# A gated attention block on eight cores: softmax buffers halved, two stream slots more, products with x in three fp32r products

**Trace summary.** One profiled execution on the slowest core, in us unless ns is written; L12 is line 12 of the kernel. 1 busy time (PEld: TensorE's weight loads), 2 busy tenths in 40 slices (PEclk: granted clock), 3 DMA queues, 4 the chain that ended last, 5 costly groups with the idle time before them and its releaser, 6 DMA issues.

```text
span 876.5 us, 7775 instructions; the slowest of 8 cores (867.8 to 876.5 us)
## 1 busy us (share of the span) xinstructions
PE 711.6 (81%) x3398; PEld 348.9 (40%) x3398; DVE 133.8 (15%) x238; ACT 119.5 (14%) x199; POOL 8.4 (1%) x18
## 2 busy tenths in 40 slices
PE   7999999999999999999997666666656666565666
PEld 6785776655445655576332111111111122111111
DVE  3865112210112222411100000000000000000001
ACT  4732111101212332102101000000000000001000
POOL 1000000000000000000000000000000000000000
PEclk8999999999999999999999999999999999999998
DMA  8937999997999999999999999999999999999992
GB/s 280 330 126 251 316 297 336 293 299 234 321 342 338 289 322 338 341 333 323 322 338 341 334 333 338 334 334 338 337 332 338 338 338 338 338 342 333 342 329 80
DMA packets 39569, 274.07 MB, mean 313 GB/s; under 512 B 4643, under 2 KB 4643, under 8 KB 7408
## 3 DMA queue, kind: packets, MB, share of 16 engines
q1 hardware_dynamic: 38304, 269.56, 92.1%
q0 software_dynamic: 1232, 4.01, 2.0%
HBM read 272.98 MB, written 0.58 MB: 312 GB/s over the span
## 4 chain that ended last, share of the span: by engine, by line
PE 52%; DMA 46%; DVE 1%; issue 0%; ACT 0%; SPq 0%; DVEq 0%; ACTq 0%
DMA raw<-in_stream 45%; PE ob L747 17%; PE acc L698 15%; PE acc L895 5%; PE acc L790 4%; PE acc L804 2%; PE ob L777 2%; PE ob L762 2%; PE misc L948 1%; DMA x_t<-in_x_turned 1%; PE ob L882 1%; PE tw L919 1%; PE tw L934 0%; PE tw L859 0%; PE tw L907 0%
## 5 line engine op out<-in xcount | busy, mean ns | idle before, releaser
L747 PE MATMUL ob<-raw,h_t 128*64 128x512 f32 (+1 forms) x768 | 171.5, 572 | 101.6 <-DMA raw<-in_stream 101.6
L747 PEld LDWEIGHTS ob<-raw,h_t 128*64 128x64 f32 x768 | 49.0, 137 | 219.2 <-DMA raw<-in_stream 145.3
L747 PE MATMUL ob<-raw,f_t 128*64 128x512 f32 x352 | 85.5, 605 | 47.8 <-DMA raw<-in_stream 46.6
L747 PE MATMUL ob<-raw,x_own 128*64 128x512 f32 x384 | 87.2, 598 | 0.0
L747 PEld LDWEIGHTS ob<-raw,f_t 128*64 128x64 f32 x352 | 21.4, 136 | 110.7 <-DMA raw<-in_stream 83.1
L698 PE MATMUL acc<-h_hi,w_lo 128*128 128x512 f32 x128 | 51.8, 405 | 5.0 <-DVE h_lo L1207 5.0
L698 PE MATMUL acc<-h_lo,w_hi 128*128 128x512 f32 x128 | 50.6, 395 | 0.0
L698 PE MATMUL acc<-h_hi,w_hi 128*128 128x512 f32 x128 | 50.5, 395 | 0.0
L1429 DVE SCALAR_TENSOR_TENSOR tw_in<-ob,ff_rstd,silu 128x512 f32<-128x512 f32 (+1 forms) x6 | 4.2, 707 | 267.1 <-PE ob L747 267.1
L747 PEld LDWEIGHTS ob<-raw,x_own 128*64 128x64 f32 x384 | 25.6, 136 | 46.6 <-issue 46.4
L1200 DVE TENSOR_TENSOR w_lo<-raw,w_hi 128x1024 fp32r<-128x1024 f32 x24 | 28.7, 1219 | 54.3 <-ACT w_hi L987 54.1
(11 more groups left out here) (186 smaller groups left out, 585.4 us busy)
## 6 DMA issues: line engine op xcount, KB each, us to landing
raw<-in_stream SPq DMA_DIRECT2D x248, 1024.0 KB, 32.7
raw<-in_stream SPq DMA_DIRECT2D x8, 512.0 KB, 22.8
x_t<-in_x_turned SPq DMA_DIRECT2D x3, 1024.0 KB, 18.0
bias<-bias_d POOLq DMA_DIRECT2D x4, 512.0 KB, 12.6
x_t<-in_x_turned SPq DMA_DIRECT2D x2, 256.0 KB, 8.4
x_t<-in_x_turned SPq DMA_DIRECT2D x1, 512.0 KB, 10.0
x_own<-in_own_turned SPq DMA_DIRECT2D x1, 512.0 KB, 26.3
x<-in_own_pairs POOLq DMA_DIRECT2D x1, 512.0 KB, 10.2
```

What stands on the lines that cost most here:

```text
L747: t = mm(bank[side * OWN:(side + 1) * OWN, 0:wid], left, w[:, c:c + wid], start=kt == 0, stop=kt == KT_OF.get(b[0], KT) - 1)
```

**Starting point.**

- time, median of 3 runs: 880.04 us (877.63 to 907.44)
- profiled execution, its own time: 878.32 us
- its span on the slowest core: 876.5 us (cores 867.8 to 876.5)
- mean granted TensorE clock: 0.982 to 0.992
- TensorE, VectorE, ScalarE busy: 81%, 15%, 14% of the span
- stream queue: 269.56 MB, 92.1% of 16 engines' span

**Computes.**

```python
h = rms_norm(x, norm_mix_g)
proj = h @ w_in                      # q, k, v of both mixers, gates
o_nsa = nsa_mixer(q_n, k_cmp, v_cmp, ksl, vsl, kw, vw, nsa_gates, table_nsa)
a = softmax(q1 k1 * scale + bias) - lam * softmax(q2 k2 * scale + bias)
o_d = rms_norm(a @ v_d, diff_head_g) * (1 - lam_init)      # v_d = h @ w_vd
mixed = (g_a * (o_nsa @ w_up_nsa) + g_b * (o_d @ w_up_diff)) @ w_out
x = x + mixed
a, b = split(rms_norm(x, norm_ff_g) @ w_ff_in)
x = x + (silu(a) * b) @ w_ff_out
return rms_norm(x, norm_final_g)
```

**Change tried.** The softmax tiles `z`, `p`, `pt` and the chunk's `un`, `u_hi`, `u_lo` get one buffer each in place of two, with the waits to match. `z`, `p` and `pt` move into the region of `w_hi`, and the region `R_Z`, now 16 KB, gives two slots, `low` and `high`, in place of `softmax` and `softmax_2`. The folded probabilities are stored as `a_hi` and `a_lo`, x is split into `px_hi` (ScalarE) and the low rest (VectorE), and the products with x become three fp32r products of 256 columns in place of one of fp32. The last chunk is followed by eight light halves, and the four last softmax tiles are placed anew.

```diff
 
 NSA_AT = 2
 
-FILL = [8] * 4 + [3, 3] + [2] * 5 + [4, 4, 2, 2, 4]
+FILL = [8] * 4 + [3, 3] + [2] * 9 + [8]
 
 
 def halves_of(block, first=0, last=None):
...
 PLACES = {
     "nsa_bias": (LAST["W1", 0], AT[("V", 0), 5], 1),
     "diff_bias": (LAST["W1", 0], CHUNK_AT[9], 1),
-    "softmax": (AT[("K", 0), 2], CHUNK_AT[NSA_AT - 1], 1),
+    "low": (AT[("K", 0), 2], LAST["FA", 0], 1),
+    "high": (AT[("K", 0), 2], CHUNK_AT[CHUNKS - 3], 1),
     "quarter0": (CHUNK_AT[DH], HALVES, 2),
     "quarter1": (CHUNK_AT[2 * DH], HALVES, 2),
     "quarter2": (CHUNK_AT[3 * DH], HALVES, 2),
...
     "after_diff": (FIRST["PX", 0], HALVES, 1),
     "own": (FIRST["PX", 0], LAST["UD", 1], 1),
     "splits": (FIRST["PX", 0], FIRST["UD", 0], 1),
-    "softmax_2": (FIRST["PX", 0], LAST["FA", 0], 1),
     "roots": (FIRST["PX", 0], HALVES, 1),
     "after_vd": (LAST["VD", 1], HALVES, 2),
 }
...
     put(pe, end + 2, "d_scores", CHUNKS - 1)
     for d in range(DH):
         n = CHUNK_AT[CHUNKS - DH + 1 + d] if d < DH - 1 else end + 2
-        diff_at(pe, act, dve, put, d, n, CHUNK_AT[CHUNKS - DH + 2 + d] if d < DH - 2 else end + FILL[-1])
+        fold_at = (CHUNK_AT[-2], end, end + 2, end + FILL[-1])[d]
+        put(dve, n, "d_z", d)
+        if d == DH - 1:
+            put(act, n, "d_out", d - 1)
+            put(dve, n, "d_out", d - 1)
+        put(act, n, "d_exp", d)
+        put(dve, n, "d_scale", d)
+        put(pe, fold_at, "d_fold", d)
+        if d == DH - 1:
+            for q in range(2):
+                put(act, fold_at, "px_hi", q)
+                put(dve, fold_at, "px_lo", q)
+        if d != DH - 2:
+            put(act, fold_at, "d_out", d)
+            put(dve, fold_at, "d_out", d)
     put(act, CHUNK_AT[NSA_AT + TILES], "sigmoid", 0)
 
     for i in range(8):
-        put(dve, AT[("PX", i // 2), i % 2], "y", i)
+        n = AT[("PX", i // 2), i % 2]
+        put(dve, n, "y", i)
+        for q in range(2 * i + 2, min(2 * i + 4, 16)):
+            put(act, n, "px_hi", q)
+            put(dve, n, "px_lo", q)
     put(act, LAST["VD", 0] + 3, "sigmoid", 1)
 
     for n in range(2):
...
         bias = at("bias", [P, PAIRS + DH, S], R_A + 16 * KB)
 
         w_hi = [at(f"w_hi{n}", [P, HALF], R_HI + 4 * KB * n, F32R) for n in range(HB)]
-        un = [at(f"un{n}", [P, COLS], R_HI + 2 * KB * n) for n in range(2)]
-        u_hi = [at(f"u_hi{n}", [P, COLS], R_HI + 4 * KB + 2 * KB * n, F32R) for n in range(2)]
-        u_lo = [at(f"u_lo{n}", [P, COLS], R_HI + 8 * KB + 2 * KB * n, F32R) for n in range(2)]
+        un = at("un", [P, COLS], R_HI)
+        u_hi = at("u_hi", [P, COLS], R_HI + 2 * KB, F32R)
+        u_lo = at("u_lo", [P, COLS], R_HI + 4 * KB, F32R)
+        px_hi = [at(f"px_hi{n}", [P, COLS], R_HI + 2 * KB * n, F32R) for n in range(2)]
+        z = at("z", [P, S], R_HI + 6 * KB)
+        p = at("p", [P, S], R_HI + 8 * KB)
+        pt = at("pt", [P, NT, P], R_HI + 10 * KB)
         o_d = at("o_d", [P, 2 * DH, OWN], R_HI)
         x2 = at("x2", [P, 2, COLS], R_HI + 8 * KB)
 
...
-        z = [at(f"z{n}", [P, S], R_Z + 2 * KB * n) for n in range(2)]
-        p = [at(f"p{n}", [P, S], R_Z + 4 * KB + 2 * KB * n) for n in range(2)]
-        pt = [at(f"pt{n}", [P, NT, P], R_Z + 8 * KB + 2 * KB * n) for n in range(2)]
...
+        a_hi = at("a_hi", [P, NT, DH * OWN], R_Z + 8 * KB, F32R)
+        a_lo = at("a_lo", [P, NT, DH * OWN], R_Z + 12 * KB, F32R)
+        silu = at("silu", [P, COLS], R_Z + 12 * KB)
+        junk = at("junk", [P, COLS], R_Z + 14 * KB)
...
 
         places = [R_RING + 8 * KB * n for n in range(BASE_SLOTS)]
 
-        places += [R_A + 16 * KB, R_A + 24 * KB, R_Z]
+        places += [R_A + 16 * KB, R_A + 24 * KB, R_Z, R_Z + 8 * KB]
         places += [place for f in range(3) for place in (R_H + 8 * KB * f, R_H + 32 * KB + 8 * KB * (f + 1))]
         places += [R_A + 8 * KB * n for n in range(4)]
-        places += [R_OWN, R_HI + 4 * KB, R_Z, c_place]
+        places += [R_OWN, R_HI + 4 * KB, c_place]
         places += [R_H + 24 * KB + 8 * KB * n for n in range(2)]
         raw = [at(f"raw{n}", [P, UNIT], place) for n, place in enumerate(places)]
         w_lo = [at(f"w_lo{n}", [P, UNIT], place, F32R) for n, place in enumerate(places)]
...
-                elif name == "softmax":
+                elif name in ("low", "high"):
                     sp.wait_ge(blk_ready, 12)
+                    sp.wait_ge(roots_done, 1)
                 elif name in ("quarter0", "quarter1", "quarter2"):
                     sp.wait_ge(d_chunk_done, DH * (int(name[-1]) + 1))
                 elif name == "after_nsa":
                     sp.wait_ge(pv_done, TILES)
                 elif name == "after_diff":
                     sp.wait_ge(d_z_ready, DH)
-                elif name in ("own", "splits"):
+                elif name == "own":
                     sp.wait_ge(d_chunk_done, CHUNKS)
-                elif name in ("softmax_2", "roots"):
+                elif name in ("splits", "roots"):
                     sp.wait_ge(a_done, DH)
...
             def rows_of_x(half, b, part):
 
                 bank = ob_of((b, part))
-                if b[1] == 0 and part == 0:
+                i = 2 * b[1] + part
+                if i == 0:
                     pe.wait_ge(a_ready, DH)
-                landed(pe, half)
-                w = raw[SLOT[UNIT_NO[b, 0]]]
+                lo = w_lo[SLOT[UNIT_NO[b, 0]]]
                 for t2 in range(2):
+                    hi = px_hi[t2]
+                    pe.wait_ge(px_lo_ready, 2 * i + t2 + 1)
                     for kt in range(NT):
-                        c = part * HALF + kt * 256 + t2 * P
-                        t = mm(bank[:, t2 * 256:(t2 + 1) * 256], w[:, c:c + P], a[:, kt, :], start=kt == 0, stop=kt == NT - 1)
+                        for step, (w, of_lo, right) in enumerate(((lo, True, a_hi), (hi, False, a_lo), (hi, False, a_hi))):
+                            c = kt * P + (part * HALF + t2 * COLS if of_lo else 0)
+                            t = mm(bank[:, t2 * 256:(t2 + 1) * 256], w[:, c:c + P], right[:, kt, :], start=kt == 0 and step == 0,
+                                   stop=kt == NT - 1 and step == 2)
+                    if t2 == 0:
+                        t.then_inc(px_done, 1)
                 return t
 
             def d_values(half, b, part):
...
             def u_copy_step(k):
                 act.wait_ge(half_done, CHUNK_AT[k] + 1)
-                if k >= 2:
-                    act.wait_ge(u_turned, k - 1)
-                A(un[k % 2][:, :], ob[1][:, :], ACT.Copy).then_inc(u_copied, 1)
+                if k >= 1:
+                    act.wait_ge(u_turned, k)
+                A(un[:, :], ob[1][:, :], ACT.Copy).then_inc(u_copied, 1)
 
             def u_hi_step(k):
                 act.wait_ge(u_turned, k + 1)
-                if k >= 2:
-                    act.wait_ge(d_chunk_done, k - 1)
-                A(u_hi[k % 2][:, :], ob[1][:, :], ACT.Copy).then_inc(u_hi_ready, 1)
+                if k >= 1:
+                    act.wait_ge(d_chunk_done, k)
+                A(u_hi[:, :], ob[1][:, :], ACT.Copy).then_inc(u_hi_ready, 1)
 
             def d_exp_step(d):
                 c = slice(TILES + d, TILES + d + 1)
                 act.wait_ge(d_z_ready, d + 1)
-                if d >= 2:
-                    act.wait_ge(a_done, d - 1)
+                if d >= 1:
+                    act.wait_ge(a_done, d)
                 else:
                     act.wait_ge(pt_done, TILES + PAIRS)
-                A(p[d % 2][:, :], z[d % 2][:, :], ACT.Exp, bias=m[:, c], scale=-1.0, accum_out=l[:, c]).then_inc(d_p_exp, 1)
+                A(p[:, :], z[:, :], ACT.Exp, bias=m[:, c], scale=-1.0, accum_out=l[:, c]).then_inc(d_p_exp, 1)
+
+            def d_out_step(d):
+                if d == 0:
+                    act.wait_ge(half_done, READ_BY["high"] + 1)
+                act.wait_ge(a_done, d + 1)
+                A(a_hi[:, :, d * OWN:(d + 1) * OWN], tw[:, 0:NT * OWN].rearrange("p (k n) -> p k n", k=NT), ACT.Copy).then_inc(a_hi_ready, 1)
+
+            def px_hi_step(q):
+
+                i, t2 = q // 2, q % 2
+                landed(act, AT[("PX", i // 2), i % 2])
+                if i == 0:
+                    act.wait_ge(d_chunk_done, CHUNKS)
+                elif t2 == 0:
+                    act.wait_ge(px_done, i)
+                else:
+                    act.wait_ge(half_done, AT[("PX", (i - 1) // 2), (i - 1) % 2] + 1)
+                c = i % 2 * HALF + t2 * COLS
+                A(px_hi[t2][:, :], raw[SLOT[UNIT_NO[("PX", i // 2), 0]]][:, c:c + COLS], ACT.Copy).then_inc(px_hi_ready, 1)
...
             def d_z_step(d):
                 if d == 0:
                     v.wait_ge(d_bias_landed, 32)
                 v.wait_ge(d_chunk_done, CHUNKS - DH + 1 + d)
-                if d >= 2:
-                    v.wait_ge(d_p_exp, d - 1)
+                if d >= 1:
+                    v.wait_ge(d_p_exp, d)
                 else:
                     v.wait_ge(p_exp, TILES)
```

(75 more changed lines are left out.)

**Outcome.** Change in run time: -0.41%.

| | before | after |
|---|---|---|
| time, median of 12 runs each, same chip | 877.68 us | 874.66 us |
| ratio, 95% interval | | 0.9959 (0.9940 to 0.9979) |
| profiled execution, its own time | 878.32 us | 873.9 us |
| span of its slowest core | 876.5 us | 872.0 us |
| median span of each die's cores | 874.5, 869.8 us | 864.5, 869.3 us |

The change makes the kernel faster by 0.4%, about 3.6 us by the ratio. The kernel before, at 880.04 us over its first three runs, is at 877.68 us over twelve.

The account below looks back on a forecast made before the run. The end was taken as set by when the weight stream has all come in: its rate and the queue's standing still. Only the slots' gain counted, TensorE savings ending as waiting: 880 - 6 = 874 us, range 867 to 881.

Parts of the forecast that it names:

- What sets the end: From 455 us TensorE waits for the weight stream; TensorE time saved between 360 and 410 us by itself brings nothing.
- the two slots: Two 1 MB slots, kept through the chunks where the softmax slot was withdrawn; 5 to 6 us expected at the end.
- the hole: Queue standing still from 210 to 220 us, just before the chunks, for want of a free slot: 5.0 us.
- smaller ones before it: Smaller stretches of standing queue before 210 us, estimated at another microsecond to be won.
- the 6.2 us of two slots: Most the stream can be ahead: two 1 MB slots, each 3.1 us at 336 GB/s.
- this lead is still there at the end: Of the 5.0 us hole and about one microsecond more, 5 to 6 us were expected at the kernel's end.
- its way to a slower end: Slots freed late leave the queue empty 15 us between 300 and 400 us, giving 889 us; slower by over 2%: 0.03.
- 4 us saved in the products with x: Eight halves, each from 3.65 to 2.6 to 3.0 us, less waiting; about 4 us of TensorE time, ending as waiting.
- the wait behind y and the low half: In the products with x, TensorE waits some 0.4 us a half for the low half behind y.
- The last softmax under eight halves: Eight halves cover the 5.9 us from last scores to first product with x better than two; worth 2 us.
- Single buffers cost little: One buffer instead of two costs little, since TensorE's order already ends the earlier reader first.

**Why the prediction was right, and where it was off.**

The forecast was 874 us, a gain of 5 to 6 us, in a range of 867 to 881 us; measured were 874.66 us, 0.9959 of a kernel before that itself came out at 877.68 us. So the time was met, but the gain was 3.6 us, some 2 us short. That 874 was met so closely is luck: the forecast started from 880.04 us, the median of three runs, which was 2.4 us too high, and this cancels the gain that was 2.4 us too large.

**What sets the end: right for the kernel before.** The forecast said that the end is set by when the stream has come in, and that TensorE time saved between 360 and 410 us brings the end no nearer by itself. The runs made to test this were on a second chip, on which the kernel before took 869.5 us. Leaving half of the products with x out of the kernel before, 13 us of TensorE time, gave 0.9984 of its time: a tenth of it reached the end. With the new slots it no longer holds: there the same 13 us are worth 3.4 us (0.9966 to 0.9927, with intervals that do not touch). As for the fp32r products themselves, the new kernel with its products put back to fp32 has 0.9966 where the changed kernel has 0.9959 on the first chip, no difference that the intervals allow to tell.

**The main cause: the two slots.** They let the queue, the stream of weight transfers, run on before the chunks, the 16 blocks of differential scores that begin at 213 us. The mean DMA share from 210 to 220 us rose from 0.46 to 0.79 and the unit that the stream reaches at that point landed 7.1 us earlier. With the slots and the new order of the light halves (the gates and up-projections that follow each chunk), but the products with x in fp32, the kernel took 866.58 us against 869.47 us before on the second chip, 0.9966 (0.9951 to 0.9982). The order can't have made the lead: it differs only from the twelfth chunk on, and the lead was 7.2 us at 225 us on this chip too. With one of the two slots the ratio was 0.9984 (0.9967 to 1.0000), and a lead of 3.7 us at 225 us was down to nothing at 341 us, as the queue stood still for want of the second slot from 300 to 310 us. The forecast had the hole filled wholly; 2.1 us of it stayed, but smaller ones before it were filled (the mean share from 120 to 195 us rose from 0.976 to 0.991, about 1 us), and the 6.2 us of two slots were a fair size for the lead: it was 7.1 us at 225 us, and 5.6 us for the unit issued at 367 us.

**The step that failed: that this lead is still there at the end.** It is paid back in part at 400 us. There the slots come free at the pace of the products with x: one half of them and one of the products between them take 4.6 us, so 1 MB comes free in 4.6 us, against 3.1 us that its transfer takes; the queue lives on what it has outstanding. The kernel before entered this stage with 5.4 earlier transfers outstanding and was down to 2.4 at 406 us; the changed kernel entered with 3.1 and was down to 1.5, and ran empty in between: DMA share 0.91 from 395 to 410 us where it was 0.995. The lead fell from 5.6 to 3.4 us there. One pair of runs shows it by its times: with half of the products with x left out the stage is 13 us shorter, the hole is gone, and the slots are worth 5.0 us (0.9927 against 0.9984 for the kernel before with the same cut), which is what the forecast had for them. Two more runs fit, by their traces, but their intervals overlap those they are compared with. With VectorE's low halves of x put ahead of y, which it works out of a finished half, the stage ends 3.1 us earlier than with fp32 products (mean of the eight cores), the hole is gone and the ratio is 0.9945. With the old order of the light halves the hole is deeper (0.73) and the ratio is 0.9978. The forecast named this as its way to a slower end, with 15 us of empty queue; its true size is 15 x (0.995 - 0.91) = 1.3 us of empty queue from 395 to 410 us. On the second chip there was a further 1.2 us from 360 to 370 us (mean share 0.88 with fp32 products, 1.00 with one slot), just ahead of the stage.

**The term that was mis-sized: 4 us saved in the products with x.** Three fp32r products in place of one in fp32 were to shorten this stage by 4 us. On the slowest cores the stage lasts 36.6 us where it lasted 36.9, and on cores at a granted clock of 1.00 throughout it lasts 35.1 where it lasted 35.2, so 0.1 to 0.2 us were saved. A product starts 119 ns after the last, as estimated (110 to 125), and the wait behind y and the low half was 0.46 us in six of the seven places (4.58 - 3.12 - 1.0), as estimated too. But a half takes 3.12 us and not the 2.8 in the middle of the estimate, 0.3 x 8 = 2.4 us, and between the first two halves there is no other product for TensorE to do, so that the wait there is 1.37 us and not 0.4: 1.0 us. The clock is a part that the forecast did not have: on the slowest core the first half took 4.64 us at a granted clock of 0.66 from 369 to 374 us, a mix of 1.2 and 2.4 GHz, after 1.3 us without work. The other seven cores had the same 1.3 us without work and kept 1.00, so what made the clock fall stays open; in the kernel before six of eight cores lost clock there. Calling the term worthless for the end was the other half of the error: with the new slots this stage sets when slots come free at 400 us. With the low halves ahead of y on VectorE, which takes the waits out and makes the stage 4.4 us shorter at the same clock, the ratio was 0.9945, against 0.9966 with fp32 products on the same chip; the sign is the one that this account asks for, though the intervals overlap.

**The last softmax under eight halves.** Priced at 2 us of TensorE time that do not count for the end. The first product with x came 0.3 us earlier and not 2: at 369.9 us where it was 370.2 us, means of the eight cores. Putting the old order back, in which four light halves and not eight follow the last chunk, gave 0.9978 where the changed kernel has 0.9959, with intervals that overlap and on two chips. The order may be part of the gain; this is not shown.

**Single buffers cost little: right as far as the traces go.** The softmax and chunk tiles have one buffer now where they had two. Through the chunks both chains of waits show the same pieces with the same lengths (2.75 us of scores, 0.44 of turn, 2.73 of light halves), and no wait for a buffer stands among them.

On the passes: the Trainium skill, page "FP8 and Floating Point Precision", section "TensorE Precision Notes", has true fp32 take four passes through the array. The traces agree roughly: inside a half, products of 256 columns start 2 x 216 = 432 ns apart in fp32 and 119 ns in fp32r at a granted clock of 1.00, a factor of 3.6; over whole halves it is 3.65 us for 8 against 3.12 us for 24, a factor of 3.5. On the shift at 300 us: page "DMA: Bandwidth & Descriptors" of the Trainium skill, section "Issuing engines are not separate DMA queues", says that transfers started by ScalarE, SyncE or GpSimd run on the same 16 DMA engines and interleave. This window of the changed kernel, in which GpSimd gathers a bias, agrees: the stream has 31% of the 16 engines' time and the gather 64%, with 179 GB/s in all at a share of 0.96:

```profile
300.00:310.00 10.00, 10.00 (x54) 5.93 (x52) 2.54 (x10) 3.65 (x10) 1.24 (x2) 1.00 0.96 179
```

What stays open: how much of the 0.9959 belongs to the order of the light halves and how much to the slots, since no run had the one without the other at a difference clear of the noise; and the changed kernel was not timed on the second chip. In the two profiled executions the last unit landed 5.3 us earlier, not 3.4 to 3.6, so the loss at the end rests on the runs and not on these two traces.

**What to carry to other kernels.**

In a kernel whose end is set by one long stream, count the transfers that are outstanding at every stage, not only the share of the queue. A lead won by more slots can be cut in a later stage where little is outstanding, and time saved on the engine that frees the slots in that stage, worth little before (1.4 us of 13), begins to count once the lead is there (3.4 us of 13). When a product is split for a faster form, look at what VectorE has to do between one product and the next, and put the piece that the next product waits for first; here that made the stage 4.4 us shorter.

**What the hardware showed beyond that.**

Fp32r products of 256 columns with 128x128 weights start 119 ns apart, though each weight load is recorded with a median of 192 ns and each product with 283 ns: loads and products overlap, and only the distance of the starts tells the cost (24 products in 2.8 us from the first start to the last). A full share of the queue does not mean a full rate: 0.96 came with 179 GB/s while GpSimd's gather of a bias ran, and 1.00 with 337 GB/s without it. In those ten microseconds the 1.05 MB of the gather took 64% of the 16 engines' time, and the 0.72 MB of the stream 31%.
